# Decode rows' mixer laid between tiles 5 and 6 instead of 3 and 4 in a fused decoder layer

**Trace summary.** One profiled execution on the slowest core, in us unless ns is written; L12 is line 12 of the kernel. 1 busy time (PEld: TensorE's weight loads), 2 busy tenths in 40 slices (PEclk: granted clock), 3 DMA queues, 4 the chain that ended last, 5 costly groups with the idle time before them and its releaser, 6 DMA issues.

```text
span 2398.5 us, 39696 instructions; the slowest of 8 cores (2372.0 to 2398.5 us)
## 1 busy us (share of the span) xinstructions
PE 2314.0 (96%) x13350; PEld 1152.5 (48%) x13594; DVE 1220.1 (51%) x2395; ACT 1015.6 (42%) x2141; POOL 197.5 (8%) x475
## 2 busy tenths in 40 slices
PE   5999999899999999999899999999999999999998
PEld 2665444444444444444444444444444444444584
DVE  3343447544753665475443276446536753754333
ACT  4131236433652653465224265346535732742111
POOL 2011100010010001001101000100100010000000
PEclk9999999999999999999999999999999999999999
DMA  8989876886887659679987464853866566557562
GB/s 170 227 199 229 271 221 200 239 270 144 257 242 248 209 169 299 220 196 241 265 238 247 135 243 161 284 212 110 281 220 212 176 219 218 189 157 256 161 213 96
DMA packets 94743, 512.19 MB, mean 214 GB/s; under 512 B 14176, under 2 KB 14592, under 8 KB 53776
## 3 DMA queue, kind: packets, MB, share of 16 engines
q1 hardware_dynamic: 81584, 427.14, 53.3%
q0 software_dynamic: 7632, 47.32, 12.9%
q10 hardware_dynamic: 5328, 35.17, 4.5%
HBM read 483.61 MB, written 93.20 MB: 240 GB/s over the span
## 4 chain that ended last, share of the span: by engine, by line
PE 86%; DMA 6%; issue 2%; DVE 2%; ACT 2%; POOL 0%; ACTq 0%; SPq 0%; DVEq 0%; POOLq 0%
PE ps L739 39%; PE ps L781 19%; PE ps L890 6%; PE ps L730 6%; PE ps L769 5%; PE ps L865 4%; PE psT L924 2%; PE psT L704 2%; DMA xsb<-x_mid 1%; DMA xsb<-x_prompt 1%; DMA ring<-w_ff 1%; DMA ring<-scr_ff 1%; PE ps L939 1%; PE ps L907 1%; DMA x_mid<-xsb 1%
## 5 line engine op out<-in xcount | busy, mean ns | idle before, releaser
L739 PE MATMUL ps<-xF,ring 128*128 128x512 bf16 x4794 | 1119.6, 382 | 13.5 <-DVE tb L1482 2.9
L739 PEld LDWEIGHTS ps<-xF,ring 128*128 128x128 bf16 x4928 | 471.4, 98 | 563.5 <-issue 43.2
L781 PE MATMUL ps<-ring,gT 128*128 128x512 bf16 x2007 | 464.4, 380 | 8.6 <-DMA ring<-scr_ff 1.8
L1482 DVE SCALAR_TENSOR_TENSOR tb<-tb,ps 128x512 f32<-128x512 f32 (+1 forms) x352 | 241.9, 687 | 425.1 <-ACT tb L1182 340.8
L1182 ACT ACTIVATE tb<-ps 128x512 f32<-128x512 f32 x308 | 184.0, 597 | 464.6 <-PE ps L739 448.7
L1486 DVE TENSOR_TENSOR gT<-tb,ps 128x512 bf16<-128x512 f32 (+1 forms) x330 | 227.4, 689 | 190.5 <-PE ps L739 158.4
L781 PEld LDWEIGHTS ps<-ring,gT 128*128 128x128 bf16 x2068 | 196.0, 98 | 231.3 <-issue 14.4
L1158 ACT ACTIVATE junk<-ps 128x1024 bf16<-128x1024 f32 (+1 forms) x96 | 98.3, 1023 | 279.3 <-PE ps L781 161.9
L1249 ACT ACTIVATE arena<-ps,ust 128x256 bf16<-128x256 f32 (+1 forms) x384 | 177.0, 470 | 82.1 <-DVE ust L1533 53.7
L1772 POOL TENSOR_SCALAR stat<-stat 128x1 f32<-128x1 f32 (+1 forms) x199 | 47.5, 239 | 1779.7 <-ACT junk L1158 909.0
L890 PE MATMUL ps<-xM,wmix 128*128 128x512 bf16 x690 | 164.9, 379 | 0.6
(11 more groups left out here) (205 smaller groups left out, 1847.1 us busy)
## 6 DMA issues: line engine op xcount, KB each, us to landing
ring<-scr_ff SPq DMA_DIRECT2D x238, 1024.0 KB, 8.7
xsb<-x_mid SPq DMA_DIRECT2D x96, 512.0 KB, 6.1
xsb<-x_prompt SPq DMA_DIRECT2D x64, 512.0 KB, 9.3
x_mid<-xsb SPq DMA_DIRECT2D x48, 512.0 KB, 9.0
ring<-w_ff POOLq DMA_DIRECT2D x17, 1024.0 KB, 14.6
scr_ff<-ring SPq DMA_DIRECT2D x17, 1024.0 KB, 16.0
scr_ff<-w_ff POOLq DMA_DIRECT2D x17, 1024.0 KB, 14.3
arena<-x_mid SPq DMA_DIRECT2D x32, 512.0 KB, 8.0
```

Of the source, the lines that this page charges most:

```text
L739: m = pe.matmul(ps[:, k, :], lhsT=w[:, kc, c0:c0 + 128], rhs=x[:, kc, 0:NT], start=kc == 0, stop=kc == 7)
L781: m = pe.matmul(ps[0:pn, pk + half, :], lhsT=lt, rhs=out_piece(n)[:, fc % 4, half * 512:(half + 1) * 512], start=fc == 0, stop=fc == NFC - 1)
L1482: i = dve.scalar_tensor_tensor(out=t, in0=t, scalar=1.0, in1=gate, op0=ALU.add, op1=ALU.mult)
```

**Timings so far.**

- time, median of 3 runs: 2393.24 us (2392.5 to 2401.47)
- profiled execution: 2400.09 us
- its span, slowest core (6): 2398.5 us
- spans of cores 0 to 7: 2392.8, 2393.0, 2391.3, 2380.4, 2372.0, 2392.1, 2398.5, 2391.0 us
- TensorE (PE) busy: 2314.0 us, 96%
- VectorE, ScalarE, GpSimd busy: 1220.1, 1015.6, 197.5 us
- HBM read, written: 483.61, 93.20 MB
- mean granted clock, core 6: 0.993

**Reference program.**

```python
def decoder_layer(x, lp, mk, mv, conv_buf, h0, swa_cache):
    x = x + 0.5 * rms_norm(swiglu(rms_norm(x, ln_ffn1_pre), w_ffn1_in, w_ffn1_out), ln_ffn1_post)
    xn = rms_norm(x, ln_mix_pre)
    q_swa, k_swa, v_swa, q_mem, x_rnn, g_rnn = jnp.split(xn @ w_in, IN_SPLITS, axis=-1)
    if swa_cache is None:
        o_swa, nk, nv = swa_prompt(...)      # causal band of 128, sinks, 8 heads over 2 kv heads
    else:
        o_swa, nk, nv = swa_sample(...)      # decode rows: 128 cached k/v rows each
    o_mem = mem_attend(q_mem, mk, mv)        # 256 memory rows, 4 heads; decode rows have caches of their own
    u, new_conv = causal_conv(x_rnn, conv_buf, conv_w, conv_b)
    h, h_last = rg_lru(u, h0, ...)
    o = jnp.concatenate([o_swa, o_mem, h * jax.nn.gelu(g_rnn)], axis=-1) @ w_out
    x = x + rms_norm(o, ln_mix_post)
    x = x + 0.5 * rms_norm(swiglu(rms_norm(x, ln_ffn2_pre), w_ffn2_in, w_ffn2_out), ln_ffn2_post)
    return x, nk, nv, new_conv, h_last
```

**Modification.** The decode rows go between tiles 5 and 6 in the mixer's stream. The waits that named tile 3 as the one ahead of them name it by AHEAD, now 5. Decode step 0 counts 3.0 instead of 1.0, so step 1 comes two units later. By the weights the decode steps now begin at about 0.33 of pass 9 and end at 0.22 of pass 10, and the mixers of tiles 4 and 5 come about 1.1 passes earlier. The two copies of the sliding-window caches, 127 rows each, are issued in passes 11 and 12 instead of 9 and 10.

```diff
--- before.py
+++ after.py
@@ -35,7 +35,8 @@
 FIRST_NORMS_AT = [("o", 5, 0), ("o", 5, 3), ("o", 6, 0), ("o", 6, 3), ("o", 7, 0), ("o", 7, 3), ("o", 8, 0), ("o", 8, 2), ("o", 8, 5)]
 LAG = 6
 
-MIX_ORDER = [0, 1, 2, 3, SMP, 4, 5, 6, 7]
+MIX_ORDER = [0, 1, 2, 3, 4, 5, SMP, 6, 7]
+AHEAD = MIX_ORDER[MIX_ORDER.index(SMP) - 1]
 MIX_FROM = 1
 MIX_TO = 13
 MIX_TO_FC = 10
@@ -146,8 +147,8 @@
 RG_LAST = 28 + 25
 
 
-S_WIDE = {12: 2.0, 13: 1.5, 19: 1.5, 20: 2.0, 21: 1.5}
-CACHE_COPY_AT = [(9, "g", 0, 12), (10, "g", 0, 12)]
+S_WIDE = {0: 3.0, 12: 2.0, 13: 1.5, 19: 1.5, 20: 2.0, 21: 1.5}
+CACHE_COPY_AT = [(11, "g", 0, 12), (12, "g", 0, 12)]
 
 
 def weight(ev):
@@ -1787,21 +1788,21 @@
 
         def sample_early(k):
             if k == 0:
-                pv_mm.wait_ge(pool, (3, 11))
-                u_step.wait_ge(pool, (3, 1, 3))
-                hist.wait_ge(pool, ("x", 4))
+                pv_mm.wait_ge(pool, (AHEAD, 11))
+                u_step.wait_ge(pool, (AHEAD, 1, 3))
+                hist.wait_ge(pool, ("x", AHEAD + 1))
                 mb_in[mb(0)].then_inc(pool.dma_start(out=MB[mb(0)], in_=mem_kT[0]), ("k", 0), 16)
             elif k == 8:
-                out_mm.wait_ge(pool, ("post", 1, 3, 3))
+                out_mm.wait_ge(pool, ("post", 1, AHEAD, 3))
                 s_in[0].then_inc(pool.dma_start(out=KTs[:, :, 0:128], in_=swa_kT.rearrange("p (b k) -> p b k", b=DB)), "kT", 16)
 
         def sample(k):
             if k == 0:
-                out_mm.wait_ge(pool, ("post", 1, 3, 3))
-                res_done.wait_ge(pool, ("post", 1, 3, 3))
-                y_out[5].wait_ge(pool, ("post", 1, 3, 3))
-                rg_dve.wait_ge(pool, ("o", 3, 1))
-                pt_done.wait_ge(pool, (3, 11))
+                out_mm.wait_ge(pool, ("post", 1, AHEAD, 3))
+                res_done.wait_ge(pool, ("post", 1, AHEAD, 3))
+                y_out[5].wait_ge(pool, ("post", 1, AHEAD, 3))
+                rg_dve.wait_ge(pool, ("o", AHEAD, 1))
+                pt_done.wait_ge(pool, (AHEAD, 11))
                 s_in[1].then_inc(pool.dma_start(out=Vs, in_=swa_vp.rearrange("p (b k) -> p b k", b=DB)), "v", 16)
                 mb_in[mb(1)].then_inc(pool.dma_start(out=MB[mb(1)], in_=mem_kT[1]), ("k", 1), 16)
                 pool.memset(QB, 0.0)
@@ -1995,8 +1996,8 @@
 
         def sample(k):
             if k == 0:
-                res_done.wait_ge(sp, ("post", 1, 3, 3))
-                rg_dve.wait_ge(sp, ("o", 3, 1))
+                res_done.wait_ge(sp, ("post", 1, AHEAD, 3))
+                rg_dve.wait_ge(sp, ("o", AHEAD, 1))
                 s_in[2].then_inc(sp.dma_start(out=s_cv, in_=st_conv.rearrange("p (c j b) -> p c j b", c=2, j=3)), "cv", 16)
                 s_in[3].then_inc(sp.dma_start(out=s_h0, in_=st_h.rearrange("p (c b) -> p c b", c=2)), "h", 16)
             elif k == 4:
```

**Predicted.** TensorE was taken to bound the kernel. Gains of 4.1 (weights), 1.8 (ring) and 3.6 us (clock) made 9.5; less 1.5 for the new place, net 8 us, 2393 to 2385 us, range 2376 to 2394.

**Effect.** Change in run time: +0.36%.

The kernel became slower: 2407.02 us (2395.68 to 2817.57, 21 runs) against 2394.29 us (2389.12 to 2780.93, 21 runs). The ratio to the kernel before is 1.0036, 95% interval 1.0026 to 1.0046, so about 8.6 us. Some executions of either kernel had one die, or both, at a lower clock; they are in these medians and ranges, and not in the ratio. The profiled execution's span on its slowest core, 7, is 2405.4 us; the other cores lie between 2374.7 and 2402.5 us.

The account below looks back on a forecast made before the run.

Parts of the forecast that it names:

- The wait for the decode rows' projection weights: Decode step 1, old place: TensorE stands 4.1 us for its projection weights; two more units, about 6.9 us, remove this.
- The ring wait of 1.8 us: End of pass 6, with its last w_ff cast: the decode rows leave there, so this 1.8 us wait goes.
- tiles 4 and 5 move at no cost: Mixers of tiles 4 and 5 come one pass earlier; claimed to cost nothing.
- The 3.6 us that the clock costs in the first stretch: Old place, 60 us from 1140: mean granted clock 0.94 costs 3.6 us of full speed, expected back.
- the second stretch: Old place, 60 us from 1260: TensorE idle 5.2 us, clock 0.97 costing 1.8 us; no gain in the sum.
- The waits for the cache loads: Decode rows' mixer: waits for mem_vp, 4.9 us, and mem_kT, 2.3 us, were expected to stay.
- The cache loads meet the burst of ring loads: New place, end of pass 9: the last mem_vp loads meet the ring loads, for which 1.5 us is given back.
- The strongest way to a slower end: End of pass 9: both mem_vp loads take 20 to 25 us, giving about 2406 us; slower by over 0.5%: chance 0.08.

**Why the prediction was wrong.**

The forecast was 2385 us, 8 us faster; the kernel became 8.6 us slower, ratio 1.0036 (1.0026 to 1.0046). The main cause is a transfer that the forecast did not look at. The rows of the tile behind the decode rows are loaded at the first step of the exchange, two units before TensorE transposes them. The move put this exchange some 35 us behind the turn of pass 9 to pass 10. There seven ring pieces, four cache loads and an output store share the DMA engines, and on six cores the in-order SyncE queue, which stands behind that store, holds the load back besides. The load took 12 to 14 us, TensorE waited 6.2 to 9.8 us on every core, and its clock fell to the half level meanwhile. With that one load issued at decode step 14, in pass 9, and nothing else changed, the kernel took 2395.13 us, ratio 1.0006 (0.9990 to 1.0023): the loss is gone.

The step that failed is the one that sized the new place. The forecast gave back 1.5 us for it. Measured, in the mean of the cores, the time in which TensorE stood in passes 9 and 10 rose from 4.0 to 16.0 us, and the half level cost about 3.7 us more where it had cost nothing.

Point by point:

- **The wait for the decode rows' projection weights goes: right.** It was 3 to 7 us by core and is on no core after. In the new place it would have been 1.0 to 3.6 us without the room.
- **The ring wait of 1.8 us goes with the old place: wrong.** Pass 6 now holds the exchange to tile 4 and its row loads beside the last w_ff cast, and seven of the eight cores wait 2.1 to 4.7 us there for a ring piece, where four had waited 0.2 to 1.8 us. Up to 5.5 us more stand at the output phase of pass 9. That tiles 4 and 5 move at no cost was wrong by this, though the room has a share in it: with the move alone the gaps of pass 6 were 1.8 us in the mean of the cores, with the room as well 3.9.
- **The 3.6 us that the clock costs in the first stretch of the old place come back: wrong.** Over 1140 to 1200 us the granted clock of core 6 is 0.94 as before, as a ring wait of 4.7 us stands there in place of the 4.1 us for the weights. What came back was the second stretch, 0.97 to 1.00 on core 6, for which the forecast had counted nothing. And the new place lost as much again: its second window has 0.95 on core 7, as TensorE stood for 9.8 us in it.
- **The waits for the cache loads stay: they fell.** The forecast left 7.2 us of them in; they were 4.5 to 7.9 us by core and are 0.9 to 3.5 us. This was a gain that it had not counted, and why they fell was not taken apart.
- **The cache loads meet the burst of ring loads, and 1.5 us is given back: the mis-sized term.** The meeting was seen, but its price was put on the wrong transfer. The mem_vp loads themselves landed in 12.6 us in the median (core 7), against 10.8 before (core 6), and cost 0.5 to 1.9 us of waiting. The transfers without slack were an output store, 25.1 us, and the row load held up by it, 13 us against some 6 in the middle of a pass.
- **The strongest way to a slower end, 2406 us by mem_vp loads of 20 to 25 us: the time nearly, by luck, the mechanism not.** One of those loads on each core did slow down, to 13.3 to 19.7 us, and the other three landed in 8 to 14 us, but TensorE stood for them no longer than 1.9 us. The same burst acted through the row loads.
- **The room costs nothing elsewhere: not considered.** Two more units in the total shift every mixer step a little. Tile 1's first transposes in pass 2 came one point earlier while their rows landed no earlier than before, and the wait for them grew from 3 to 6 us up to 6 to 8 us on the cores that have it. Passes 2 to 4 were 471 us in four kernels with the larger total and 465 to 468 us in four without. But with the total kept by squeezing decode steps 2 to 11 the ratio was 1.0039, so this is shown as a cost of those passes, not of the kernel. With the room put into the old place alone the kernel took 2408.91 us, ratio 1.0055 (1.0037 to 1.0072), with 15.3 us of ring waits on its slowest core where a wait for weights had been.

The Trainium skill, "DMA: Bandwidth & Descriptors", section "Issuing engines are not separate DMA queues", says that transfers started by different engines run on the same 16 DMA engines and interleave. The trace agrees: the store from the SyncE queue took 25.1 us while GpSimd's cache loads and the ring pieces were under way, at a DMA share of 0.97.

How much of the wait is the queue's order and how much the traffic is shown only in part. With the blocking row loads of pass 11 moved behind tile 6's load, that load left 3.5 us sooner in the mean of the cores and still took 9 to 15 us; the kernel took 2401.1 us, ratio 1.0022 (1.0009 to 1.0034), an interval that overlaps that of the changed kernel. On the two cores of the changed kernel where the queue's stop did not reach the load, TensorE still waited 6.2 and 6.7 us. So the traffic alone makes most of the wait, and the queue adds up to some 3 us to it (an estimate, from these two and the 9.8 us of the worst core).

What stays open: the size of pass 2's share in the end, why the room in the old place brings the two ring waits, and why the cache waits fell.

**What to carry to other kernels.**

Before a stage is moved, list every transfer that it or its neighbour issues with little room, and ask of each what traffic and what queue it meets in the new place; the waits that the old place shows are only those of the old place. A load that a moved stage hands to its successor is better issued as early as its buffer is free than at the step that needs it. And room given by weight in a stream laid evenly is taken from all other steps, so look where they land too.

**What the runs showed of the hardware that I had not expected.**

- A 512 KB store issued behind seven 1 MB loads took 25.1 us to complete, and the in-order queue that waited for it issued nothing for 16.7 us, 1704.15 to 1720.83. With tile 6's load already done, a stop of 18 us in the same queue still cost TensorE some 3 us, by a row load of 64 KB that left late behind it, took 12.3 us and held up VectorE.
- The half level of the clock went with the waits: in pass 10 every core of the changed kernel had one stretch of it, 7 to 10 us long, that began within the wait of 6.2 to 9.8 us for tile 6's rows. The kernel before, without that wait, had none in pass 10.
- The costs of two changes did not add up. The move alone had the ratio 1.0032, the room alone, in the old place, 1.0055, and both together 1.0036. Where the room stands and what its steps then coincide with decided its price, not its size.
